# A mixture-of-experts layer on one core: the first team's token gather in two halves, one ahead of the first gate products and one behind them

## The chip, the cores and the metric

The kernel runs on one core of a Trainium2 chip. The metric is device time in microseconds, the median of the runs of one program. A profiled execution of the same program supplies the trace; its own time is shown beside its span, and it is not one of the runs of the median.

## The reference

One layer of a decoder trunk over 512 tokens of 1024 numbers, all float32: a mixing block (RG-LRU and causal pooling branches, merged and projected, added to the input), then a mixture of experts, then a gated per-layer embedding and a last norm. The change sits where the first block hands over to the experts:

```python
group_logits = uf @ w_rg + b_rg                      # 4 groups: take the best
exp_logits = (uf @ w_re + b_re).reshape(n, 4, 8)     # 8 experts in it: take the best two
...
h = jax.nn.silu(xblk @ w_gate_e[e]) * (xblk @ w_up_e[e])
return h @ w_down_e[e]                               # for each of 32 experts, 1024 -> 512 -> 1024
...
contrib = y[dest] * w_s[:, None]                     # each token: a weighted sum of its two experts
```

Every expert works only on the tokens routed to it; with 512 tokens and two choices that is 32 tokens an expert in the mean. All 32 experts' weights, 96 matrices of 1024 x 512 float32 (2 MB each), have to be read.

## The kernel before, in words

The kernel is written engine by engine: each engine's instructions stand in the order in which the code issues them, and semaphores (`wait_ge`, `then_inc`) tie the engines together. Nothing reorders them.

*Weights.* SyncE (SP) issues all weight loads, in the order of use, into nine slots of SBUF. The first nine matrices (gate and up of experts 0 to 3, down of expert 0) are loaded while the mixing block ends. After that a load waits until the products that read its slot are through: `part_used` for a quarter or half of the first gate or up products, `gate_psum`, `gate_up_psum` and `y_psum` for whole ones.

*Routing.* The 512 tokens stand in four row tiles of 128. VectorE finds each token's two experts (`route`), for the tiles 0 and 1 and then 2 and 3. TensorE sums the one-hot choices of earlier tokens (`places`), which gives each token its place within its expert. VectorE turns places into `pick` (`find_places`, `make_pick`): for each token tile a matrix of 128 tokens by 4 experts by 64 places with a one where the token goes.

*Gather.* Experts are taken in teams of four (256 places) and pairs of two. TensorE gathers a team's tokens by a product of the token rows with `pick`: out comes x transposed, `xT(k)`, for eight chunks k of 128 features. The rows stand as two fp32r parts, `rows_high` and `rows_low`, so a team takes 8 chunks x 4 tiles x 2 parts = 64 products, each with its own 128 x 128 weights (the rows) and 256 moving columns (`pick`). For the first team these come in two lots: tiles 0 and 1 while VectorE still routes tiles 2 and 3, then tiles 2 and 3. The low part of the last tile is made late, by VectorE (`rows_split`, L441); the others by GpSimd. ScalarE copies `xT` out of PSUM, scaled (L960).

*Experts.* For each pair TensorE forms gate products, up products and, after VectorE's hidden products and a transpose, down products, all plain f32 with 64 weight columns and 512 moving columns. `gather_info` fetches each place's token number and gate weight with tiny products. Between a pair's products stand the next team's gather (`gather_next`), the transposes and the down products of the pair before. `keep_busy` issues filler products that nobody reads.

Names and lines of before that matter here: all products have L1507 (`mm`); `find_places` L1275 with its steps L1279 and L1282, `make_pick` L1289, `rows_split` L441, rounds L1349, the first team's gather L1793 to L1810, `gate_or_up` L1713, refills of the first slots L585 to L599 (issued at L519).

Of the kernel before, what the change touches and what calls it, by code (L numbers as in the profile page):

```python
# [15 lines left out]
ALU = mybir.AluOpType  # L16
# [21 lines left out]
def build(nc, x, p, norm_mix_g, w_in, conv_w, conv_b, w_rg, b_rg, w_ig, b_ig, lru_lambda, w_pool, pool_scale,  # L38
# [54 lines left out]
    with ctx:  # L93
# [168 lines left out]

        def y_bank(m, h):

            return bank[h if m < PAIRS - 1 else 4 + h]
# [170 lines left out]
        def rows_split(eng, api, i):  # L436

            eng.wait_ge(rows_high_ready, i + 1)
            if i >= 1:
                eng.wait_ge(rows_psum, 2 * i)  # L440
            api.tensor_tensor(rows_low(i), h1_by_k(i), rows_high(i), ALU.subtract).then_inc(rows_low_ready, 1)  # L441
# [212 lines left out]
        def _(pool):  # L654
# [20 lines left out]
            nc.gpsimd.iota(iota[:, :], pattern=[[1, C]], base=0, channel_multiplier=0,  # L675
# [72 lines left out]
        def _(act):  # L748
# [207 lines left out]

            def copy_xT(at, k):
# [19 lines left out]
            with act.Fori(0, rounds) as r:  # L977
                n0 = act.snap(r * PAIRS)
                for k in range(KD):
                    copy_xT(n0 * 2, k)  # L980
                act.wait_ge(rounds_ready, 1)
                act.reg_load(rounds, rounds_i[0:1, 0:1])
                for team in range(TEAMS):
# [6 lines left out]
                    if team < TEAMS - 1:  # L990
                        act.wait_ge(gate_up_psum, n0 + (2 * team + 2))
                        for k in range(KD):
                            copy_xT(n0 * 2 + KD // 2 * (team + 1), k)
# [98 lines left out]
        def _(dve):  # L1092
# [55 lines left out]
            after(v.tensor_scalar(rcount[:, :], iota[:, 0:PAD], 1.0, None, ALU.add))  # L1148
            v.reciprocal(rcount[:, :], rcount[:, :]).then_inc(prm_ready, 1)
# [125 lines left out]
            def find_places(half):  # L1275
# [9 lines left out]
            def make_pick(team, at=slice(0, TT)):  # L1285

                n = at.stop - at.start
                where = place[:, TEAM * team:TEAM * (team + 1), at].rearrange("p e i -> p i e")
                v.tensor_tensor(pick[:, at, :, :], iota[:, :].unsqueeze(1).unsqueeze(1).to_broadcast([P, n, TEAM, C]),  # L1289
                                where.unsqueeze(3).to_broadcast([P, n, TEAM, C]), ALU.is_equal).then_inc(pick_ready, 1)  # L1290
# [48 lines left out]
            find_places(0)  # L1339
            row_rstd(TT - 2)  # L1340
# [604 lines left out]
```

## Time and profile before

| | us |
|---|---|
| median of 3 runs | 882.74 (882.72 to 883.56) |
| profiled execution, its own time | 881.89 |
| span of that execution, first to last instruction | 880.1 |
| TensorE busy | 834.1 (95%) |
| VectorE busy | 340.0 (39%) |
| ScalarE busy | 270.5 (31%) |
| GpSimd busy | 91.4 (10%) |
| DMA, mean over the span | 288 GB/s |

The chain that ended last is TensorE for 70% of the span and DMA for 17%. These shares are means over stages that differ: the dense block until about 345 us, the routing until 356, the experts until about 810, the embedding and the last norm after that. Times in rows are microseconds from the start of the span. A f32 product leaves two records in the trace, an fp32r or bf16 product one; fp32r is named f32 there.

### The profile page before, as it was taken

The numbers are of one execution on the slowest core, as the hardware profiler recorded it, in microseconds if no ns is written. First come the engines' busy times: TensorE is split into PE (matmuls) and PEld (weight loads), VectorE is DVE, ScalarE is ACT, GpSimd is POOL, SyncE is SP. The second block draws the span as 40 slices with busy tenths as digits, with TensorE's granted clock in tenths as the row PEclk, the third lists the DMA queues.
The fourth block names the chain that finished last, engine by engine and source line by source line (L and its number), as shares of the span: only waits on it lengthen the run. The fifth ranks groups of instructions, "written<-read, shape, count | busy, mean of one in ns | idle before, by whom it ended". The sixth has DMA issues, their size and how long they took to land.

```text
span 880.1 us, 10387 instructions
## 1 busy us (share of the span) xinstructions
PE 834.1 (95%) x4297; PEld 523.1 (59%) x4297; DVE 340.0 (39%) x484; ACT 270.5 (31%) x393; POOL 91.4 (10%) x68
## 2 busy tenths in 40 slices
PE   7999999999999999999999999989899797789996
PEld 5888888788888888536535354353353353333686
DVE  7899449962652615411020120101101202005765
ACT  7666347733332236202020200101001001000777
POOL 3436370000000003000000000000000000001000
PEclk9999999999999999999999999999899999999998
DMA  8222222211525766799999999999999999999902
GB/s 241 102 85 96 96 95 96 96 49 49 190 96 203 293 269 265 289 426 425 398 425 432 426 427 428 425 428 430 428 428 426 428 426 429 428 421 363 355 5 95
DMA packets 45192, 253.33 MB, mean 288 GB/s; under 512 B 8853, under 2 KB 9945, under 8 KB 31834
## 3 DMA queue, kind: packets, MB, share of 16 engines
q1 hardware_dynamic: 42696, 248.21, 69.5%
q0 software_dynamic: 2304, 4.20, 1.2%
q8 instruction: 34, 0.56, 0.3%
q10 hardware_dynamic: 146, 0.27, 0.1%
q14 instruction: 12, 0.10, 0.0%
HBM read 246.37 MB, written 10.49 MB: 292 GB/s over the span
## 4 chain that ended last, share of the span: by engine, by line
PE 70%; DMA 17%; SPq 5%; DVE 4%; ACT 3%; issue 2%; DVEq 0%; ACTq 0%
PE bank L1507 68%; DMA ring<-in_w_down_e_dram 14%; DMA ring<-in_w_ple_gate_dram 2%; SPq L519 1%; SPq L630 1%; DVE ring L1178 1%; DVE ring L1158 1%; PE bank L1761 1%; SPq L532 1%; DMA ring<-in_w_in_dram 1%; ACT ring_rounded L414 0%; PE bank L1864 0%; SPq L527 0%; PE bank L1580 0%; ACT ring L799 0%
## 5 line engine op out<-in xcount | busy, mean ns | idle before, releaser
L1507 PE MATMUL bank<-ring_rounded,ring_rounded 128*128 128x512 f32 (+1 forms) x696 | 244.4, 389 | 0.2 <-DVE ring_rounded L1169 0.2
L1507 PE MATMUL bank<-r_rounded,ring_rounded 128*128 128x512 f32 (+1 forms) x744 | 234.4, 389 | 0.4 <-DVE ring_rounded L1113 0.4
L1507 PEld LDWEIGHTS bank<-r_rounded,ring_rounded 128*128 128x128 f32 x744 | 138.9, 188 | 30.2 <-DVE ring_rounded L1113 0.6
L1507 PEld LDWEIGHTS bank<-ring_rounded,ring_rounded 128*128 128x128 f32 x696 | 130.5, 188 | 27.8 <-issue 0.7
L1507 PE MATMUL bank<-ring,gain 128*64 128x512 f32 x472 | 119.7, 612 | 17.4 <-issue 16.1
L1507 PE MATMUL bank<-ring,hT 128*64 128x512 f32 x400 | 111.0, 617 | 6.3 <-DMA ring<-in_w_down_e_dram 6.3
L1507 PE MATMUL bank<-ring,junk 128*64 128x512 f32 x472 | 115.5, 592 | 0.0
L1507 PEld LDWEIGHTS bank<-ring,gain 128*64 128x64 f32 x472 | 36.8, 140 | 84.2 <-issue 81.7
L974 ACT ACTIVATE r<-bank,factor 128x512 f32<-128x512 f32 x16 | 11.0, 687 | 233.0 <-PE bank L1507 233.0
L1507 PEld LDWEIGHTS bank<-ring,junk 128*64 128x64 f32 x472 | 37.9, 137 | 70.9 <-issue 70.8
L1386 DVE TENSOR_SCALAR r<-bank,factor 128x512 f32<-128x512 f32 x16 | 12.0, 751 | 154.6 <-PE bank L1507 154.6
L419 DVE TENSOR_TENSOR ring_rounded<-ring,ring_rounded 128x2048 fp32r<-128x2048 f32 x21 | 49.0, 2342 | 54.5 <-ACT ring_rounded L414 54.5
L1507 PEld LDWEIGHTS bank<-ring,hT 128*64 128x64 f32 x400 | 34.6, 142 | 52.6 <-issue 46.1
L1507 PEld LDWEIGHTS bank<-pick,r_rounded 128*128 128x128 f32 x512 | 61.9, 192 | 6.5 <-issue 5.7
L414 ACT ACTIVATE ring_rounded<-ring 128x2048 fp32r<-128x2048 f32 x28 | 53.4, 1912 | 38.1 <-DMA ring<-in_w_in_dram 12.2
L1507 PE MATMUL bank<-pick,r_rounded 128*128 128x256 f32 x512 | 63.7, 285 | 0.6 <-DVE pick L1289 0.6
L738 POOL DMA_INDIRECT expert_rows<-r,row_i x16 | 16.6, 1034 | 447.3 <-DVE r L1386 447.3
L1507 PE MATMUL bank<-ring_rounded,r_rounded 128*128 128x512 f32 (+1 forms) x152 | 57.0, 379 | 0.0
L1380 DVE SCALAR_TENSOR_TENSOR sig<-bank,factor,sig 128x512 f32<-128x512 f32 x16 | 12.0, 751 | 107.1 <-PE bank L1507 107.1
L969 ACT ACTIVATE sig<-bank,factor 128x512 f32<-128x512 f32 x16 | 11.0, 687 | 121.7 <-PE bank L1507 113.9
L1376 DVE SCALAR_TENSOR_TENSOR sig<-bank,factor,sig 128x512 f32<-128x512 f32 x16 | 12.0, 750 | 90.0 <-ACT sig L969 90.0
L1507 PE MATMUL bank<-r,hT 128*64 128x512 f32 x80 | 37.0, 617 | 4.7 <-DMA ring<-in_w_down_e_dram 4.7
(239 smaller groups left out, 775.1 us busy)
## 6 DMA issues: line engine op xcount, KB each, us to landing
ring<-in_w_up_e_dram SPq DMA_DIRECT2D x29, 2048.0 KB, 29.6
ring<-in_w_gate_e_dram SPq DMA_DIRECT2D x24, 2048.0 KB, 27.8
ring<-in_w_down_e_dram SPq DMA_DIRECT2D x22, 2048.0 KB, 31.4
ring<-in_w_in_dram SPq DMA_DIRECT2D x18, 1024.0 KB, 7.3
r<-in_w_gate_e_dram SPq DMA_DIRECT2D x5, 2048.0 KB, 25.7
r<-in_w_down_e_dram SPq DMA_DIRECT2D x4, 2048.0 KB, 33.6
ring<-in_w_down_e_dram SPq DMA_DIRECT2D x7, 1024.0 KB, 29.8
ring<-in_w_up_e_dram SPq DMA_DIRECT2D x6, 1024.0 KB, 10.8
```

Of the source, the lines that this page charges most:

```text
L414: nc.scalar.activation(high_half(n, h), whole_half(n, h), ACT.Copy).then_inc(high_ready, 1)
L419: api.tensor_tensor(low_half(n, h), whole_half(n, h), high_half(n, h), ALU.subtract).then_inc(low_ready[low_engine[n, h]], 1)
L519: sp.dma_start(expert_slots[n % LEAD][:, part], src[:, part]).then_inc(landed_, 16)
L532: sp.dma_start(diag[64 * odd:64 * odd + 64, :, w, 64 * odd:64 * odd + 64], src[0].rearrange("(c two) i j -> two i c j", two=2)[odd]).then_ ...
L630: sp.dma_start(wple, w_ple[0].rearrange("(k p) n -> p k n", p=P)).then_inc(wple_in, 16)
L738: nc.gpsimd.indirect_dma_start(out=y_rows, out_offset=bass.IndirectOffsetOnAxis(ap=row_i[:, m:m + 1], axis=0), in_=yrow(m), in_offset=None ...
L969: nc.scalar.activation(sig[:, :], bank[2][:, :], ACT.Sigmoid, scale=factor[:, m, 1:2]).then_inc(sig_ready, 1)
L974: nc.scalar.activation(yrow(m)[:, HALF:D], y_bank(m, 1)[:, :], ACT.Copy, scale=factor[:, m, 0:1]).then_inc(y_stored, 1)
L1376: v.scalar_tensor_tensor(out=sig[:, :], in0=bank[2][:, :], scalar=factor[:, m, 1:2], in1=sig[:, :], op0=ALU.mult, op1=ALU.mult).then_inc(g ...
L1380: v.scalar_tensor_tensor(out=sig[:, :], in0=bank[3][:, :], scalar=factor[:, m, 1:2], in1=sig[:, :], op0=ALU.mult, op1=ALU.mult).then_inc(h ...
L1386: v.tensor_scalar(yrow(m)[:, 0:HALF], y_bank(m, 0)[:, :], factor[:, m, 0:1], None, ALU.mult).then_inc(y_stored, 1)
L1507: return nc.tensor.matmul(*a, **k)
```

## The change

1. The first team's gather is split by pairs of experts. Products of the first pair and of the second pair have 128 moving columns each, and each goes to two banks of its own (`first_bank`). For the tiles 0 and 1 both pairs stand where the gather stood; for the tiles 2 and 3 the first pair stands there, and the second pair behind the first gate products and the info products. Four filler products between the two lots go.
2. `pick` of the tiles 2 and 3 is made in two halves, the second after the number of rounds. VectorE waits for the whole first gather before it overwrites `pick` for team 1.
3. ScalarE copies the first pair's `xT` and then the second's, in pieces half as wide; counters of `xT_psum`, `xT_ready` and `pick_ready` follow.
4. Places are counted from one (the iota starts at 1), so the step that subtracted one goes, and an add ahead of a reciprocal at the kernel's start.
5. The low part of the last row tile is made in two steps, chunks 0 to 3 and 4 to 7.

```diff
+        GATHERED = KD // 2 * (TEAMS + 1)
+        def first_bank(pair, k):
+            return bank[4 + 2 * pair + k // 4][:, k % 4 * 2 * C:(k % 4 + 1) * 2 * C]
...
-        def rows_split(eng, api, i):
+        def rows_split(eng, api, i, ks=slice(0, KD)):
...
-            nc.gpsimd.iota(iota[:, :], pattern=[[1, C]], base=0, channel_multiplier=0,
+            nc.gpsimd.iota(iota[:, :], pattern=[[1, C]], base=1, channel_multiplier=0,
...
+            def copy_first_xT(at, pair, k):
+                act.wait_ge(xT_psum, at + (pair * KD // 2 + 2 * (k // 4) + 2))
+                experts = slice(pair * 2 * C, (pair + 1) * 2 * C)
+                nc.scalar.activation(xT(k)[:, experts], first_bank(pair, k), ACT.Copy,
+                                     scale=gain_col[:, k:k + 1]).then_inc(xT_ready, 1)
...
                 for k in range(KD):
-                    copy_xT(n0 * 2, k)
+                    copy_first_xT(gathered, 0, k)
                 act.wait_ge(rounds_ready, 1)
                 act.reg_load(rounds, rounds_i[0:1, 0:1])
+                for k in range(KD):
+                    copy_first_xT(gathered, 1, k)
...
-            after(v.tensor_scalar(rcount[:, :], iota[:, 0:PAD], 1.0, None, ALU.add))
-            v.reciprocal(rcount[:, :], rcount[:, :]).then_inc(prm_ready, 1)
+            v.reciprocal(rcount[:, :], iota[:, 0:PAD]).then_inc(prm_ready, 1)
...
-                after(v.scalar_tensor_tensor(out=cand[:, at, :],
+                after(v.scalar_tensor_tensor(out=place[:, 0:NE, at].rearrange("p e i -> p i e"),
...
-                after(v.tensor_scalar(place[:, 0:NE, at].rearrange("p e i -> p i e"), cand[:, at, :], -1.0, None, ALU.add))
-                make_pick(0, at)
...
             find_places(0)
+            make_pick(0, slice(0, 2))
...
             find_places(1)
+            make_pick(0, slice(2, TT), 0, 2)
             dve.wait_ge(rows_low_ready, TT - 1)
-            rows_split(dve, v, TT - 1)
+            rows_split(dve, v, TT - 1, slice(0, KD // 2))
+            rows_split(dve, v, TT - 1, slice(KD // 2, KD))
             after(v.tensor_reduce(t4[:, 0, 0:1], bank[2][:, 4 * NE:5 * NE], AX.X, ALU.max))
             v.tensor_scalar(rounds_i[:, :], t4[:, 0, 0:1], 1.0 / C, 0.5 - 0.5 / C, ALU.mult, ALU.add).then_inc(rounds_ready, 1)
+            make_pick(0, slice(2, TT), 2, TEAM)
...
+                    if team == 0:
+                        dve.wait_ge(xT_psum, r * GATHERED + KD)
...
+            def gather_first(pair, k, i, parts=(rows_high, rows_low), stop=False):
+                for part in parts:
+                    ins = mm(first_bank(pair, k), part(i)[:, k, :],
+                             pick[:, i, 2 * pair:2 * pair + 2, :].rearrange("p e c -> p (e c)"),
+                             start=(i == 0 and k % 4 == 0 and part is rows_high), stop=(stop and k % 4 == 3 and part is rows_low))
+                return ins
...
-                for k in range(KD):
-                    for i in range(2):
-                        gather_k(bank[4 + k // 2], k, i, start=(i == 0 and k % 2 == 0), stop=False)
-                keep_busy(4)
+                for pair in range(2):
+                    for k in range(KD):
+                        for i in range(2):
+                            gather_first(pair, k, i)
                 places(1)
                 keep_busy(12)
...
                 for k in range(KD):
-                    gather_k(bank[4 + k // 2], k, TT - 2, start=False, stop=False)
-                    gather_k(bank[4 + k // 2], k, TT - 1, (rows_high,), start=False, stop=False)
-                pe.wait_ge(rows_low_ready, TT)
+                    gather_first(0, k, TT - 2)
+                    gather_first(0, k, TT - 1, (rows_high,))
                 for k in range(KD):
-                    ins = gather_k(bank[4 + k // 2], k, TT - 1, (rows_low,), start=False, stop=(k % 2 == 1))
-                    if k % 2 == 1:
-                        ins.then_inc(xT_psum, 1)
+                    if k % 4 == 0:
+                        pe.wait_ge(rows_low_ready, TT + k // 4)
+                    ins = gather_first(0, k, TT - 1, (rows_low,), stop=True)
+                    if k % 4 == 3:
+                        ins.then_inc(xT_psum, 2)
                 pe.wait_ge(rounds_ready, 1)
-                gate_or_up(r, n0, 0, 0)
+                gate_or_up(r, n0, x0, 0, 0)
...
                 gather_info(0)
                 gather_info(1)
-                gate_or_up(r, n0, 0, 1)
+                pe.wait_ge(pick_ready, r * (TEAMS + 2) + 3)
+                for k in range(KD):
+                    gather_first(1, k, TT - 2)
+                    ins = gather_first(1, k, TT - 1, stop=True)
+                    if k % 4 == 3:
+                        ins.then_inc(xT_psum, 2)
+                gate_or_up(r, n0, x0, 0, 1)
```

On TensorE, at the end of the gather's first lot (tiles 0 and 1; `r_rounded_58` and the other rounded names are the high and low parts of the rows, `routed_bf` the one-hot choices, `before,ones` the fillers), before:

```order
L1507 MATMUL bank<-pick,r_rounded_58 128x256
L1507 MATMUL bank<-pick,r_rounded_57 128x256
L1507 MATMUL bank<-before,ones 128x128 x4
L1507 MATMUL bank<-routed_bf,before 128x32
L1507 MATMUL bank<-routed_bf,ones 128x32 x2
```

and in the changed kernel:

```order
L1530 MATMUL bank<-pick,r_rounded_58 128x128
L1530 MATMUL bank<-pick,r_rounded_57 128x128
L1530 MATMUL bank<-routed_bf,before 128x32
L1530 MATMUL bank<-routed_bf,ones 128x32 x2
L1530 MATMUL bank<-routed_bf,before 128x32
```

The gather products ahead of these rows are 32 before and 64 now, half as wide; the four fillers ahead of the places are gone.

On TensorE, behind the first gate products (`ring,gain` and `ring,junk` are gate or up products, `info,pick` the info products), before:

```order
L1507 MATMUL bank<-ring,junk 64x512 x2
L1507 MATMUL bank<-info,pick 64x3 x16
L1711 ISA
L1507 MATMUL bank<-ring,gain 64x512 x8
L1507 MATMUL bank<-ring,junk 64x512 x8
```

and in the changed kernel, where "..." stands for 30 more gather products:

```order
L1530 MATMUL bank<-ring,junk 64x512 x2
L1530 MATMUL bank<-info,pick 64x3 x16
L1849 REGISTER_ALU
L1530 MATMUL bank<-pick,r_rounded_58 128x128
L1530 MATMUL bank<-pick,r_rounded_57 128x128
...
L1742 ISA
L1530 MATMUL bank<-ring,gain 64x512 x8
L1530 MATMUL bank<-ring,junk 64x512 x8
```

The second pair's 32 products of the tiles 2 and 3 now stand between the info products and the up products.

On VectorE, from the one-hot choices of the tiles 2 and 3 to the number of rounds, before:

```order
L1272 TENSOR_TENSOR routed_bf<-sig,hT 128x64
L1273 TENSOR_TENSOR sig<-sig,hT 128x64
L1343 TENSOR_TENSOR g<-lg,t 128x16
L1344 TENSOR_TENSOR t<-t 128x4
L1279 SCALAR_TENSOR_TENSOR sig<-bank,sig 128x64
L1282 TENSOR_SCALAR place<-sig 128x2x32
L1289 TENSOR_TENSOR pick<-iota,place 128x512
L441 TENSOR_TENSOR r_rounded_57<-r,r_rounded_58 128x1024
L1348 TENSOR_REDUCE t<-bank 128x1
L1349 TENSOR_SCALAR rounds_i<-t 128x1
```

and in the changed kernel:

```order
L1288 TENSOR_TENSOR routed_bf<-sig,hT 128x64
L1289 TENSOR_TENSOR sig<-sig,hT 128x64
L1359 TENSOR_TENSOR g<-lg,t 128x16
L1360 TENSOR_TENSOR t<-t 128x4
L1295 SCALAR_TENSOR_TENSOR place<-bank,sig 128x2x32
L1303 TENSOR_TENSOR pick<-iota,place 128x2x128
L447 TENSOR_TENSOR r_rounded_57<-r,r_rounded_58 128x512 x2
L1366 TENSOR_REDUCE t<-bank 128x1
L1367 TENSOR_SCALAR rounds_i<-t 128x1
L1303 TENSOR_TENSOR pick<-iota,place 128x2x128
```

The place is written by one step, the pick ahead of the split has half its columns, and its other half stands behind the rounds.

## Rows read from the trace of the kernel before

**Rows 1.** Chain that ended last, whole span: start us, us, what.

```profile
218.66 106.60 PE bank L1507 x468
...
332.89 0.88 PE bank L1580 x8
...
355.09 0.24 DVE place L1282
355.35 0.70 DVE pick L1289
356.10 22.34 PE bank L1507 x143
...
523.17 31.41 DMA ring<-in_w_down_e_dram
```

**Rows 2.** Stretches: busy us and instructions by engine, granted clock, DMA share, rate.

```profile
core 0: us, PE busy (x) PEld busy (x) DVE busy (x) ACT busy (x) POOL busy (x), PEclk, DMA share, GB/s
358.30:363.30 5.00, 5.00 (x32) 2.87 (x33) 2.17 (x11) 3.03 (x8) 0.00 (x0) 1.00 0.08 19
364.00:372.00 8.00, 8.00 (x68) 3.38 (x66) 2.27 (x6) 1.97 (x2) 0.00 (x0) 1.00 0.96 357
372.00:434.00 62.00, 62.00 (x374) 31.71 (x370) 7.41 (x13) 5.42 (x11) 1.18 (x1) 1.00 1.01 424
434.00:438.00 4.00, 4.00 (x22) 1.62 (x20) 1.36 (x2) 0.69 (x1) 0.97 (x1) 1.00 0.85 295
440.00:800.00 360.00, 330.71 (x1830) 145.87 (x1828) 50.14 (x86) 35.36 (x73) 11.58 (x12) 0.98 1.01 427
```

**Rows 3.** Timeline of SP's issues: start us, us, line, out<-in, count.

```profile
362.10 0.33 SPq L519 DMA_DIRECT2D ring<-in_w_down_e_dram  x1
...
434.54 0.33 SPq L512 DMA_DIRECT2D ring<-in_w_gate_e_dram  x1
```

**Rows 4.** Who TensorE waited for, 356 to 523 us: total us, times, longest.

```profile
PE bank L1507 <- DVE pick L1289: 0.6, 1, 0.6
```

**Rows 5.** Timeline of TensorE: start us, us, line, out<-in, weights, moving, count [idle before].

```profile
349.26 4.08 PE L1507 MATMUL bank<-pick,r_rounded 128*128 128x256 f32 x32
...
354.36 0.19 PE L1507 MATMUL bank<-routed_bf,before 128*128 128x32 bf16 x1 [0.78 <-DVE routed_bf L1272]
...
360.12 3.65 PE L1507 MATMUL bank<-ring,gain 128*64 128x512 f32 x16
...
367.04 1.05 PE L1507 MATMUL bank<-info,pick 128*64 128x3 f32 x32
...
396.37 7.94 PE L1507 MATMUL bank<-pick,r_rounded 128*128 128x256 f32 x64
```

**Rows 6.** The page's costliest groups: count, busy us, mean ns of one, idle before.

```profile
L1507 PEld LDWEIGHTS bank<-pick,r_rounded 128*128 128x128 f32 x512 | 61.9, 192 | 6.5 <-issue 5.7
...
L1507 PE MATMUL bank<-pick,r_rounded 128*128 128x256 f32 x512 | 63.7, 285 | 0.6 <-DVE pick L1289 0.6
```

**Rows 7.** Timeline of weight loads, the last logit products.

```profile
348.59 0.52 PEld L1507 LDWEIGHTS bank<-fold,hT 100*128 100x128 f32 x4 [0.79 <-ACT hT L947]
```

**Rows 8.** Timeline of VectorE, from the last pick of team 0 on.

```profile
355.35 0.69 DVE L1289 TENSOR_TENSOR pick<-iota,place 128x512 fp32r<-128x512 f32 x1
355.96 2.13 DVE L441 TENSOR_TENSOR r_rounded<-r,r_rounded 128x1024 fp32r<-128x1024 f32 x1
...
358.23 0.15 DVE L1349 TENSOR_SCALAR rounds_i<-t 128x1 int32<-128x1 f32 x1
...
368.53 1.22 DVE L1289 TENSOR_TENSOR pick<-iota,place 128x1024 fp32r<-128x1024 f32 x1
```

**Rows 9.** Timeline of ScalarE, the first copies of the gathered tokens.

```profile
359.51 1.57 ACT L960 ACTIVATE gain<-bank,gain_col 128x256 f32<-128x256 f32 x4 [3.34 <-PE bank L1507]
```

**Rows 10.** Timeline of VectorE near the kernel's start.

```profile
24.91 0.17 DVE L1148 TENSOR_SCALAR rcount<-iota 128x16 f32<-128x16 f32 x1
...
27.90 0.75 DVE L1158 SCALAR_TENSOR_TENSOR ring<-bank,prm,ring 128x511 f32<-128x511 f32 x1 [0.39 <-ACT ring L799]
```

More of the change, by code:

```diff
@@ L992, in _ @@
                         for k in range(KD):
-                            copy_xT(n0 * 2 + KD // 2 * (team + 1), k)
+                            copy_xT(gathered + KD // 2 * (team + 2), k)
                     if team >= 1:
@@ L1278, in find_places, with make_pick @@
                 dve.wait_ge(routed_ready, 2 * half + 2)
-                after(v.scalar_tensor_tensor(out=cand[:, at, :],
+                after(v.scalar_tensor_tensor(out=place[:, 0:NE, at].rearrange("p e i -> p i e"),
                                              in0=bank[2][:, 2 * half * NE:2 * (half + 1) * NE].rearrange("p (i e) -> p i e", i=2),
                                              scalar=1.0, in1=routed[:, at, :], op0=ALU.add, op1=ALU.mult))
-                after(v.tensor_scalar(place[:, 0:NE, at].rearrange("p e i -> p i e"), cand[:, at, :], -1.0, None, ALU.add))
-                make_pick(0, at)
-            def make_pick(team, at=slice(0, TT)):
+            def make_pick(team, at=slice(0, TT), first=0, last=TEAM):
                 n = at.stop - at.start
-                where = place[:, TEAM * team:TEAM * (team + 1), at].rearrange("p e i -> p i e")
-                v.tensor_tensor(pick[:, at, :, :], iota[:, :].unsqueeze(1).unsqueeze(1).to_broadcast([P, n, TEAM, C]),
-                                where.unsqueeze(3).to_broadcast([P, n, TEAM, C]), ALU.is_equal).then_inc(pick_ready, 1)
+                where = place[:, TEAM * team + first:TEAM * team + last, at].rearrange("p e i -> p i e")
+                v.tensor_tensor(pick[:, at, first:last, :],
+                                iota[:, :].unsqueeze(1).unsqueeze(1).to_broadcast([P, n, last - first, C]),
+                                where.unsqueeze(3).to_broadcast([P, n, last - first, C]), ALU.is_equal).then_inc(pick_ready, 1)
             for t, (kind, c) in enumerate(tiles):
@@ L1711, in wait_landed, with gate_or_up @@
                 pe.wait_ge(slot_full[n % LEAD], r * round_ + first)
-            def gate_or_up(r, n0, m, which, midway=None):
+            def gate_or_up(r, n0, x0, m, which, midway=None):
                 experts = (2 * m, 2 * m + 1)
@@ L1722, in gate_or_up @@
                 for k in range(KD):
-                    if which == 0 and m % 2 == 0:
-                        pe.wait_ge(xT_ready, n0 * 4 + (4 * m + k + 1))
+                    if which == 0 and (m % 2 == 0 or m == 1):
+                        pe.wait_ge(xT_ready, x0 + ((0, KD)[m] if m < 2 else 4 * m + KD) + k + 1)
                     for e in experts:
@@ L1733, in gate_or_up, with down @@
                 ins.then_inc(gate_up_psum if which else gate_psum, 1)
-            def down(r, n0, m):
+            def down(r, n0, x0, m):
                 experts = (2 * m, 2 * m + 1)
@@ L1763, in transpose_hidden, with team_info @@
                 ins.then_inc(hT_psum, 1)
-            def team_info(n0, team):
-                pe.wait_ge(xT_ready, n0 * 4 + (KD * team + KD))
+            def team_info(n0, x0, team):
+                pe.wait_ge(xT_ready, x0 + KD * (team + 2))
                 pe.wait_ge(row_ready, n0 + 2 * team)
@@ L1772, in gather_next @@
             def gather_next(r, n0, team):
-                pe.wait_ge(pick_ready, r * (TEAMS + 1) + (team + 3))
+                pe.wait_ge(pick_ready, r * (TEAMS + 2) + (team + 4))
                 pe.wait_ge(row_ready, n0 + (2 * team + 2))
@@ L1826, in _ @@
                     if team >= 2:
-                        team_info(n0, team)
+                        team_info(n0, x0, team)
                         transpose_hidden(n0, 2 * team - 1)
-                    gate_or_up(r, n0, 2 * team, 0)
+                    gate_or_up(r, n0, x0, 2 * team, 0)
                     if last:
@@ L1832, in _ @@
                     if team == 1:
[L1833 to L1834 removed]
+                        team_info(n0, x0, team)
+                    gate_or_up(r, n0, x0, 2 * team, 1)
                     if not last:
                         gather_next(r, n0, team)
[L1837 removed]
+                    down(r, n0, x0, 2 * team - 1)
                     transpose_hidden(n0, 2 * team)
[L1839 removed]
+                    gate_or_up(r, n0, x0, 2 * team + 1, 0)
                     if last:
                         keep_busy(24, 7)
[L1842 removed]
+                    gate_or_up(r, n0, x0, 2 * team + 1, 1)
                     if not last:
[L1844 removed]
+                        down(r, n0, x0, 2 * team)
                 transpose_hidden(n0, PAIRS - 1)
[L1846 to L1847 removed]
+                down(r, n0, x0, PAIRS - 2)
+                down(r, n0, x0, PAIRS - 1)
             rounds = pe.value_load(rounds_i[0:1, 0:1], min_val=1, max_val=S // C)
[L1850 removed]
+            pe.wait_ge(xT_ready, rounds * (2 * GATHERED))
             pe.wait_ge(p_in, 16)
```

29 lines of the change are left out of this document (12 added, 17 removed).

## The prediction

> **What bounds the kernel now.** I read first the chain of waits [rows 1], then a table of stretches with the DMA's share and rate [rows 2], then the issues of weight loads [rows 3]. The expert stage moves 96 matrices of 2 MB through nine slots. Nine are loaded ahead, and the DMA then stands nearly still from 358.3 to 363.3 us (19 GB/s), because no slot is free. The first slots come free with the first gate products of experts 0 and 1, and the first refill is issued at 362.10 [rows 3]. From 364 to 434 the DMA runs at 357 and then 424 GB/s against a steady 428; one hole follows, 434 to 438 at 295, worth 4 x (1 - 295/428) = 1.2 us; after it the rate stays at 427 until 800 [rows 2]. That hole ends with the issue at 434.54, which waited for the down products of experts 2 and 3 [rows 3]. From there the DMA is never short of free slots, and TensorE is what waits: the first wait for weights in the chain is at 523.17 [rows 1].
>
> So before 434.5 TensorE sets the clock and after it the DMA does, and the DMA has a fixed number of bytes left then. The end moves by as much as that release at 434.5 moves, call it Y. An earlier first refill with a later release at 434.5 only makes the hole longer. TensorE has nothing to give on the way: from 356 to 523 it waits once, 0.6 us for the pick at the start [rows 4]. Y is therefore the change in TensorE's time from the gather to that release, all of it on the path.
>
> Ahead of it stands a short chain [rows 1, 5]: VectorE's routing of the last two token rows, its one-hot sums on TensorE (the "places", 354.36), VectorE's place and pick, then 32 gather products from 356.10, the first gate product at 360.12.
>
> **The change part by part.** The gather of the first team now has 128 moving columns where it had 256, so its 64 products become 128. Each still loads a full 128-column weight tile of its own. All hangs on what one such product takes, c. The trace has no fp32r product with fewer than 256 columns, so I bound c from both sides.
> - With 256 columns one takes (7.94 - 0.28)/63 = 0.12 us: 64 in 7.94 us, of which the last one's own 285 ns are no spacing [rows 5, 6]. The long stretch of 512-column products takes 106.60/468 = 0.228 each [rows 1]. From 256 to 512 that is 0.42 ns a column, so 128 columns would stream in 0.12 - 0.054 = 0.067 us: the lower end.
> - The weights do not shrink with the columns. The logit products have 36 moving columns and the same 128-column f32 weights, and their four loads still stand (0.52 - 0.19)/3 = 0.11 us apart, 192 ns being one load of that width [rows 6, 7]. The transposes, 128 columns against 128-column f32 weights, take 0.88/8 = 0.11 each [rows 1].
> - Those logit products are plain f32, and two of them leave four records, so each needs two loads, 2 x 0.11 = 0.22 us. Should narrow fp32r products be run as plain f32 ones are, that is the upper end.
>
> I take c = 0.11, the transposes' row: same columns, same weight width, same four-byte type. A product of half the columns would then save 0.01 of its 0.12 us.
>
> *First two rows of tokens, both pairs.* 64 products where there were 32, starting at 349.26 as before (TensorE, not the pick, decides that start, so the earlier first pick gains nothing). 64 x 0.11 = 7.04, end 356.30. Before, 32 x 0.12 brought it to 353.1, four filler products followed, and TensorE then waited 0.78 us for the routing; the places started at 354.36 [rows 5]. That cover of 1.26 us (the four fillers are taken out) is used up: the places start 1.94 us later, and behind them VectorE's whole chain. What was hidden is now on the path.
>
> *Place in one step.* VectorE writes place straight from the product; the step at 355.09 goes, 355.35 - 355.09 = -0.26 us [rows 1].
>
> *Half a pick.* 1024 columns take 1.22 us, 512 take 0.69 [rows 8], so 256 take 0.69 - 0.27 = 0.42: -0.27. The pick lands 1.94 - 0.53 = 1.41 us later, at 357.5.
>
> *Second half of the gather, first pair.* Still 32 products at 0.11 instead of 0.12, 31 spacings: -0.4. The low halves of the last row are made in two steps of 2.13/2 = 1.07 us each [rows 8], done at 359.7; the products that need them start after 24 x 0.11 at 360.2, so this split gains nothing while c is 0.11. ScalarE's copies are half as wide (four took 1.57 [rows 9]); the first needs the 28th product instead of the 26th, and ends about when TensorE is through. Gate products start 1.41 - 0.4 = 1.0 us later, near 361.1.
>
> *Second pair behind the gate products.* 32 products that were not there: 32 x 0.11 = +3.52 us between the info products and the up products. Nothing hides them, since TensorE is the clock here. The up products, their releases and all later ones move by 1.0 + 3.5.
>
> *Waits that are new.* VectorE now waits for the second gather before it makes team 1's pick; queued behind are that pick (1.22) and the hidden products of experts 0 and 1. ScalarE copies the second pair, eight at no more than 0.39 us each [rows 9], ahead of its first sigmoid. All of that is wanted only when the up products are through, and those take as long as the gate products did, 367.04 - 360.12 = 6.9 us [rows 5]; without that cover ScalarE's eight copies would cost up to 3.1. SP and GpSimd issue the same rows in the same order. The add that goes ahead of the reciprocal took 0.17 us at 24.91, and VectorE idles 0.39 us for ScalarE soon behind it [rows 10]: nothing.
>
> Sum: +1.94 - 0.26 - 0.27 - 0.4 + 3.52 = +4.5 us. The profiled execution took 881.89 us (span 880.1 and 1.8 around it), so it would take 886.4; the median of the runs shown is 0.85 us above it, 882.74, so the forecast is 887.2 us. With c at the 256-column 0.12 the terms are +2.6 - 0.5 + 0 + 3.8 = +5.9 and 888.6.
>
> **The rivals.**
> A, *weights come fast and columns count* (c = 0.067): the first 64 products take 4.3 us and end at 353.6, ahead of the routing, so the places stand at 354.36. The pick lands at 355.5. The low halves are then the last thing, 357.7, rounds follow at 358.1 [rows 8], gate products start near 358.3, 1.8 us early, and the second pair gives back 32 x 0.067 = 2.1. Y = +0.3: 883.0, not slower to be measured. It decides if c is under about 0.08, where the first 64 still fit the cover. For it: 512 against 256 columns does scale. Against: the 36-column products do not.
> The Trainium skill, "TensorE: Matmul & The Clock Gate", section "Back-to-back issue gap", puts sustained loads and products of 128 columns at about 81 ns a product; by that figure, as an estimate, the first 64 would end 0.1 us past the cover and the sum would be +0.9. The logit loads at 0.11 are what stands against it here [rows 7].
>
> B, *narrow fp32r products run in two passes* (c = 0.22): 14.1 us for the first 64 put the places 9.0 late, the picks take 0.5 off, the next 32 add 3.1 and the second pair 7.0: +18.6, 901.3. For it: plain f32 products in this trace do need two. Against: fp32r at 256 and 512 columns does not.
>
> C, *only the first refill counts*: the DMA has work enough in hand at 434.5, the second pair's 3.5 us hide, and the end moves by 1.0: 883.7. Against it stands the hole at 434, which shows that nothing is in hand there. If A and C held together, the end would be 1.8 us earlier, 880.9: the one way to faster that I find.
>
> **How the numbers follow.** The forecast gets 0.71 (886 to 889 by itself), A 0.11, B 0.08, C 0.06, A with C 0.04. Low is 882.8, which takes in A and C, high 889.5; B and the faster case are left out, 0.12. A measurement of this kernel tells no difference under about 0.2%, 1.8 us. Faster: 0.04. Same: A and C, 0.17. Slower: the forecast and B, 0.79.
>
> **What would show it.** The spacing of the 128-column gather products: 0.11, or 0.067, or 0.22. The first places product near 356.3 instead of 354.36, with TensorE busy up to it. The first gate product near 361.1, and 32 gather products of 3.5 us between info and up. The DMA still for about 6 us instead of 5, and a new hole, at most as long as the second gather's 3.5 us, between the refills that the gate products set free and those of the up products. The release that stood at 434.5 near 439. The forecast is wrong if those 64 products end before the routing does, or if the release moves and the end does not.

## The result and the profile after

The changed kernel takes 887.85 us (median of five runs, 887.46 to 891.35) where the kernel before, beside it, takes 882.74 (882.58 to 883.56): 1.0070 of the time before, 95% interval 1.0059 to 1.0081, 5.1 us slower. Five more runs later gave 888.24, and 1.0061 (1.0048 to 1.0074). The profiled execution took 887.85, its span 886.1 against 880.1.

The timeline of TensorE after the change, from the last logit products to the up products (start us, us, engine, line, operation, out<-in, weights, moving, count; it answers to [rows 5]):

```profile
349.88 7.34 PE L1530 MATMUL bank<-pick,r_rounded 128*128 128x128 f32 x64
357.06 0.19 PE L1530 MATMUL bank<-routed_bf,before 128*128 128x32 bf16 x1
...
358.32 3.79 PE L1530 MATMUL bank<-pick,r_rounded 128*128 128x128 f32 x32
362.12 3.65 PE L1530 MATMUL bank<-ring,gain 128*64 128x512 f32 x16
365.61 3.60 PE L1530 MATMUL bank<-ring,junk 128*64 128x512 f32 x16
369.04 1.05 PE L1530 MATMUL bank<-info,pick 128*64 128x3 f32 x32
370.02 3.79 PE L1530 MATMUL bank<-pick,r_rounded 128*128 128x128 f32 x32
373.74 3.65 PE L1530 MATMUL bank<-ring,gain 128*64 128x512 f32 x16
```

Read it from the top. The first 64 gather products take 7.34 us, so one takes (7.34 - 0.27)/63 = 0.112 us, 0.27 being the last one's own length. The places product behind them has no idle time in brackets: before, TensorE waited 0.78 us there for VectorE's routing [rows 5]; now the routing waits for TensorE. Behind the info products stands the second pair's gather, 32 products, and the up products begin 4.70 us after the info products where they began 0.90 after them, at 367.94 behind 367.04 [rows 5]:

```profile
367.94 3.63 PE L1507 MATMUL bank<-ring,gain 128*64 128x512 f32 x16
```

The chain of waits in the same stretch (start us, us, what; "issue" is time in which the engine waited for nothing that the profile shows), which answers to [rows 1]:

```profile
349.21 8.30 PE bank L1530 x83
357.51 0.02 issue
357.54 0.28 DVE place L1295
357.82 0.02 issue
357.84 0.44 DVE pick L1303
358.28 0.04 issue
358.32 3.79 PE bank L1530 x32
```

Before, the chain came to the places over VectorE's routing, whose last step is the first of these lines:

```profile
354.07 0.24 DVE routed_bf L1272
354.36 0.45 PE bank L1507 x11
```

The routing on VectorE has left the chain: after the change it goes over TensorE from 349.21 to 357.51, then a short place and a short pick on VectorE, and TensorE again.

VectorE there (the column in brackets is the idle time before, and who ended it; it answers to [rows 8]):

```profile
357.54 0.27 DVE L1295 SCALAR_TENSOR_TENSOR place<-bank,sig 128x64 f32<-128x64 f32 x1 [2.32 <-PE bank L1530]
357.84 0.43 DVE L1303 TENSOR_TENSOR pick<-iota,place 128x256 fp32r<-128x256 f32 x1
358.18 2.18 DVE L447 TENSOR_TENSOR r_rounded<-r,r_rounded 128x512 fp32r<-128x512 f32 x2
...
373.85 1.23 DVE L1303 TENSOR_TENSOR pick<-iota,place 128x1024 fp32r<-128x1024 f32 x1 [3.23 <-PE bank L1530]
```

VectorE idles 2.32 us ahead of the place: that is the routing, done and waiting. The new wait ahead of team 1's pick is 3.23 us, and nobody waits for it: TensorE's list of waits from 356 to 530 us is empty.

The DMA's stretches (busy us and instructions of TensorE's products, its weight loads, VectorE, ScalarE and GpSimd, then TensorE's granted clock, DMA share, GB/s), which answer to [rows 2]:

```profile
358.30:364.60 6.30, 6.27 (x44) 4.56 (x46) 4.74 (x15) 2.18 (x8) 0.00 (x0) 1.00 0.09 38
364.60:376.00 11.40, 11.40 (x98) 6.88 (x96) 1.70 (x5) 3.28 (x9) 0.00 (x0) 1.00 0.93 333
376.00:379.00 3.00, 3.00 (x18) 1.00 (x16) 0.75 (x1) 0.98 (x2) 0.00 (x0) 1.00 0.52 183
379.00:438.00 59.00, 59.00 (x360) 30.79 (x358) 7.41 (x13) 5.43 (x11) 1.18 (x1) 1.00 1.00 416
438.00:444.00 6.00, 6.00 (x32) 2.20 (x29) 1.36 (x2) 0.69 (x1) 0.98 (x1) 1.00 0.78 279
444.00:804.00 360.00, 330.30 (x1828) 145.84 (x1826) 48.30 (x86) 35.39 (x73) 11.59 (x12) 0.98 1.01 427
```

The DMA stands nearly still for 6.3 us instead of 5.0, runs at a lower rate behind that (333 GB/s, and 357 before), has a new hole at 376 to 379 (half busy), and a longer one at 438 to 444. From 444 on it is at the 427 GB/s of before. SP's issues say the same (they answer to [rows 3]):

```profile
364.10 0.33 SPq L526 DMA_DIRECT2D ring<-in_w_down_e_dram  x1
...
440.37 0.33 SPq L519 DMA_DIRECT2D ring<-in_w_gate_e_dram  x1
```

The first refill is 2.0 us later, the release that stood at 434.54 is 5.8 us later, and the span is 6.0 us longer. Of these, 0.6 us are there when the first gather product starts (349.88 against 349.26 [rows 5]). They are not the change's: the kernel before with small edits behind that point starts it anywhere from 349.70 to 350.24, so the trace of before is an early one. From here on stretches are therefore counted from the first gather product.

| from the first gather product | before | after | forecast | measured |
|---|---|---|---|---|
| to the places | 5.10 | 7.18 | +1.94 | +2.08 |
| places to second lot | 1.74 | 1.26 | -0.53 | -0.48 |
| second lot to gate products | 4.02 | 3.80 | -0.4 | -0.22 |
| gate to info products | 6.92 | 6.92 | 0 | 0 |
| info to up products | 0.90 | 4.70 | +3.52 | +3.80 |
| up products to the release | 66.60 | 66.63 | 0 | +0.03 |
| sum | 85.28 | 90.49 | +4.5 | +5.21 |

### The profile page after: what moved, and what is told of

The parts are those of the page before. It is cut to its first block, busy times and chain, and to the rows that moved or that the text cites. A ratio compares the mean times of both kernels' runs of the same rounds, so it can differ in the third digit from the quotient of the medians.

```text
span 886.1 us, 10526 instructions
## 1 busy us (share of the span) xinstructions
PE 840.5 (95%) x4357; PEld 530.8 (60%) x4357; DVE 340.4 (38%) x484; ACT 272.1 (31%) x401; POOL 92.3 (10%) x68
## 4 chain that ended last, share of the span: by engine, by line
PE 74%; DMA 17%; SPq 3%; ACT 2%; issue 2%; DVE 2%; DVEq 0%; ACTq 0%
PE bank L1530 72%; DMA ring<-in_w_down_e_dram 15%; DMA ring<-in_w_ple_gate_dram 2%; SPq L526 1%; SPq L637 1%; PE bank L1792 1%; DMA ring<-in_w_up_b_dram 1%; ACT ring_rounded L420 0%; PE bank L1902 0%; PE bank L1603 0%; DMA gain<-in_norm_mix_g_dram 0%; DVE ring_rounded L1130 0%; ACT r_rounded L777 0%; PE bank L1543 0%; ACT ring_rounded L1019 0%
## 5 line engine op out<-in xcount | busy, mean ns | idle before, releaser
L1530 PEld LDWEIGHTS bank<-pick,r_rounded 128*128 128x128 f32 x576 | 68.7, 192 | 6.0 <-issue 5.7
L1530 PE MATMUL bank<-pick,r_rounded 128*128 128x256 f32 (+1 forms) x576 | 70.5, 283 | 0.1
```

What stands on the lines that cost most here:

```text
L1530: return nc.tensor.matmul(*a, **k)
```

## The experiments

**The second pair's place, without the rest of the change.** Theory: TensorE is the clock up to the release at 434.5 and the DMA behind it, so whatever TensorE does more ahead of the release lands at the end, and whatever it does more behind it is free. Rival C: only the first refill counts.

```diff
                 gather_info(0)
                 gather_info(1)
+                keep_busy(64)
                 gate_or_up(r, n0, 0, 1)
```

> The kernel before with 64 filler products of 128 columns (bf16, some 0.055 us each as the fillers of the kernel before show, 3.5 us in all) between the info products and the first up products: the place where the changed kernel has its second gather, and nothing else of the change. Theory (TensorE is the clock up to the release that stands at 434.5, the DMA after it): that release near 438.1, the end 3.5 us later, 886.3. Rival C (only the first refill counts): the first refill stays at 362.1 and the time at 882.7.

Measured: 886.32 us against 882.54, ratio 1.0039 (1.0026 to 1.0052), +3.8. TensorE's timeline in that run:

```profile
367.83 1.05 PE L1507 MATMUL bank<-info,pick 128*64 128x3 f32 x32
368.81 3.75 PE L1507 MATMUL bank<-before,ones 128*128 128x128 bf16 x64
372.49 3.65 PE L1507 MATMUL bank<-ring,gain 128*64 128x512 f32 x16
```

and SP's issue behind the release:

```profile
439.11 0.33 SPq L512 DMA_DIRECT2D ring<-in_w_gate_e_dram  x1
```

Info to up products: 4.66 us where the kernel before has 0.90, so the 64 fillers cost 3.76, and the end moved by as much. The release is 89.06 us behind the first gather product (350.05), 3.78 more than in the kernel before. Rival C falls.

**The same 64 products behind the release.**

```diff
                 if which == 1 and m >= 1:
                     pe.wait_ge(hT_ready, n0 + m)
+                if which == 1 and m == 5:
+                    keep_busy(64)
```

> The kernel before with the same 64 filler products ahead of the up products of experts 10 and 11, behind the release at 434.5. Theory: from there the DMA decides, TensorE has time in hand, and the end stays at 882.7 within 0.5 us. Rival (TensorE decides everywhere, so any 3.5 us of products cost 3.5): 886.3. The second rival: the fillers delay releases there and the DMA loses part of them, 883.5 to 885.

Measured: 882.92 (eleven runs), ratio 1.0006 (0.9997 to 1.0015): +0.4, not to be told from nothing. The products are there, in TensorE's timeline:

```profile
494.88 3.75 PE L1507 MATMUL bank<-before,ones 128*128 128x128 bf16 x64
```

and the DMA does not notice them, in the stretches (the last two columns are its share and rate):

```profile
444.00:800.00 356.00, 332.58 (x1874) 148.22 (x1872) 48.99 (x85) 34.64 (x72) 11.55 (x12) 0.97 1.01 427
```

The same 3.75 us of TensorE cost 3.8 us at 369 and nothing at 495. The border that the prediction drew at 434.5 lies between the two, and these runs place it no closer: at 495 TensorE does not wait for anything either, but the DMA stays at its full rate.

**Half a first lot.** The first lot holds the first pair alone, with the four fillers of before behind it.

```diff
-                for pair in range(2):
-                    for k in range(KD):
-                        for i in range(2):
-                            gather_first(pair, k, i)
+                for k in range(KD):
+                    for i in range(2):
+                        gather_first(0, k, i)
+                keep_busy(4)
...
-                             start=(i == 0 and k % 4 == 0 and part is rows_high), ...
+                             start=(i == 2 * pair and k % 4 == 0 and part is rows_high), ...
```

> The changed kernel with only the first pair's products in the first lot (32 of 128 columns instead of 64), and the four fillers of the kernel before back behind them; it leaves out the first two rows of tokens of experts 2 and 3. Theory (the first 64 products outlast the routing by 2.1 us and all of that reaches the end): the places go back by about 2 us, to where they stood before, and the end with them, 885.7 to 885.9. Rival (the first lot's delay is swallowed on the way, and the second lot alone makes the loss): the places go back, the end stays at 887.8.

> The changed kernel with only the first pair's products in the first lot, once more (first two rows of tokens of experts 2 and 3 left out), since its six times fell in two groups, near 885.5 and near 890. Theory: the lower group stands 2.1 to 2.3 us under the changed kernel, and the upper group is the same execution with a stretch of lower granted clock behind 800, where TensorE decides again. Rival: the two groups differ ahead of the release, in the first lot or in the routing.

> The changed kernel with only the first pair's products in the first lot (first two rows of tokens of experts 2 and 3 left out), one more execution with a trace: six of its twelve times lie near 885.5 to 887, six near 890 to 891, and both traces so far are of the lower group. If this one is of the upper group, theory: TensorE's granted clock stands at half in a stretch where TensorE decides, behind 800. Rival: a release ahead of 444 is late. If it is of the lower group, the cause of the upper one stays open.

The traces agree with the theory, the medians do not tell. TensorE in the first of them:

```profile
349.78 3.77 PE L1530 MATMUL bank<-pick,r_rounded 128*128 128x128 f32 x32
353.39 0.40 PE L1530 MATMUL bank<-before,ones 128*128 128x128 bf16 x4
354.88 0.19 PE L1530 MATMUL bank<-routed_bf,before 128*128 128x32 bf16 x1 [1.10 <-DVE routed_bf L1288]
```

SP's issue behind the release is at 438.19. From the first gather product to the places it is 5.10 us, as in the kernel before, and the wait for the routing is back (1.10 us). To the release it is 88.41 us against 90.49 in the changed kernel: all 2.08 us arrive. The spans of the three traced executions are 883.8, 884.3 and 884.0 against 886.1 and 886.5 of the changed kernel. But the medians of two series of six runs are 888.01 and 888.61, since the times fall in two groups, 884.7 to 887.2 and 889.6 to 890.9. All three traces are of the lower one. What makes the upper group was not seen: the granted clock of its runs is 0.981 to 0.985, that of the lower group 0.983 to 0.989, which overlaps. Two of the changed kernel's own ten times (889.01 and 891.35) may be of the same kind, and one of its six with the exchange below (889.39). Of the kernel before, the 59 times beside the runs of the experiments went no higher than 884.4. So the traces show that the first lot's 2.1 us reach the release and the end of the span, and why some executions of the split kernels take 3 to 5 us more stays open.

**Without most of the second pair's gather.**

```diff
-                for k in range(KD):
-                    gather_first(1, k, TT - 2)
+                for k in (3, 7):
                     ins = gather_first(1, k, TT - 1, stop=True)
-                    if k % 4 == 3:
-                        ins.then_inc(xT_psum, 2)
+                    ins.then_inc(xT_psum, 2)
```

> The changed kernel with 4 instead of 32 products in the second pair's gather behind the gate products; it leaves out 28 products of the last two rows of tokens for experts 2 and 3. Theory (one for one): 28 x 0.112 = 3.1 us off the changed kernel's 887.85, 884.7, and the release at 440.3 about 3.1 us earlier. Rival C (those products are hidden by the DMA's work in hand, the loss is the late first refill): 887.8, with the release earlier and the DMA's rate lower behind it.

Measured: 884.84, 3.0 under the changed kernel's 887.85 (3.1 expected). TensorE's timeline:

```profile
368.98 1.05 PE L1530 MATMUL bank<-info,pick 128*64 128x3 f32 x32
369.96 0.66 PE L1530 MATMUL bank<-pick,r_rounded 128*128 128x128 f32 x4
```

SP's issue behind the release is at 437.17 instead of 440.37, 3.2 us earlier: one for one.

**What paces a narrow product.** The 0.112 us could be the load of the weights, as the prediction held, or a slower rate for narrow moving operands that happens to give the same. Six blocks of 16 products tell them apart.

```diff
-                keep_busy(4)
+                for wide, cols in ((128, 256), (128, 128), (128, 64), (64, 256), (64, 128), (64, 64)):
+                    for n in range(16):
+                        mm(bank[3][0:wide, 0:cols], rows_high(n // 8)[:, n % 8, 0:wide], ..., start=True, stop=True)
```

> The kernel before with its four fillers behind the first 32 gather products replaced by six blocks of 16 fp32r products each, of rounded rows against picks, into a spare bank (nothing reads them): weights x moving columns 128x256, 128x128, 128x64, 64x256, 64x128, 64x64. It is read by the spacing inside each block. Theory (the load of 128-column four-byte weights sets the pace below 256 moving columns): 0.12, 0.11, 0.11 with 128-column weights; with 64-column weights 0.12, then about 0.067 for 128 columns and no more than that for 64. Rival B in a milder form (moving columns under 256 run at half the rate, and 0.11 for 128 is their streaming): 0.12, 0.11, about 0.06 with 128-column weights, and the same three figures with 64-column weights. The end moves by what the blocks take beyond the 1.26 us of cover, some 7 to 8 us.

The groups of TensorE's instructions there by shape (weights, moving, count, busy us, mean ns of one):

```profile
L1507 PE MATMUL bank<-pick,r_rounded 128*64 128x256 f32 x16 | 3.5, 403 | 0.0
L1507 PE MATMUL bank<-pick,r_rounded 128*128 128x64 f32 x16 | 1.9, 275 | 0.0
L1507 PE MATMUL bank<-pick,r_rounded 128*128 128x128 f32 x16 | 1.9, 272 | 0.0
...
L1507 PE MATMUL bank<-pick,r_rounded 128*64 128x64 f32 x16 | 1.1, 221 | 0.0
```

The same time in stretches (busy us and instructions of TensorE, granted clock, DMA share, GB/s; those under way at a stretch's edge count too):

```profile
355.68:357.37 1.69, 1.69 (x18) 1.00 1.00 412
357.43:359.12 1.69, 1.69 (x17) 1.00 0.75 315
359.28:362.39 3.11, 3.11 (x17) 0.52 0.04 18
362.39:362.80 0.41, 0.41 (x5) 0.51 0.00 0
362.82:363.52 0.70, 0.70 (x14) 1.00 0.00 0
```

With 128-column weights, 128 and 64 moving columns take the same, (1.9 - 0.27)/15 = 0.11 us each. With 64-column weights, 64 moving columns take (1.1 - 0.22)/15 = 0.059, half of it. So for these narrow products the load of the weights sets the pace, and it goes by their columns. The milder form of rival B falls: at half the rate for narrow operands, 64 columns would have taken 0.06 with wide weights too. The block of 256 columns against 64-column weights fell into a stretch at half the clock (0.52, 1.2 GHz), where it took (3.5 - 0.40)/15 = 0.21; it says nothing of that shape at 2.4 GHz. Against 64-column weights, 128 moving columns took 0.06 as well: the last twelve products of their block are at full clock again, in the 0.70 us from 362.82 to 363.52. That is half of the 0.11 that the same columns take with wide weights, and under the 0.067 that the prediction had as its lower end.

The run also repeats the reading of the path: from the first gather product the places stand at 14.63 us instead of 5.10, the release at 94.82 instead of 85.28, both 9.5 later, and its one time is 892.37 beside 882.65. Some 7 to 8 had been expected; 16 products at 0.21 instead of 0.12 make 1.4 of the difference.

**The change's small edits alone.** Places counted from one in one step, and the last two rows' picks made tile by tile with all four experts, in the kernel before.

```diff
...
             find_places(1)
+            make_pick(0, slice(2, 3))
+            make_pick(0, slice(3, TT))
...
                 for k in range(KD):
                     gather_k(bank[4 + k // 2], k, TT - 2, start=False, stop=False)
+                pe.wait_ge(pick_ready, r * (TEAMS + 2) + 3)
+                for k in range(KD):
                     gather_k(bank[4 + k // 2], k, TT - 1, (rows_high,), start=False, stop=False)
```

> The kernel before with what the change has without its split by pairs: places counted from one in a single step (-0.26), and the last two rows' picks made tile by tile, each with all four experts, the third row's gather products of 256 columns behind the first of them (-0.27). Theory: first gate products 0.53 us earlier, and all of it at the end: 882.2 where the kernel before takes 882.74. Rival: the low halves of the last row, which VectorE makes behind both picks, come up as the next thing waited for, and no more than 0.1 to 0.2 us arrive: 882.6.

Measured: 882.14 against 882.65 (eleven and seventeen runs), ratio 0.9991 (0.9982 to 1.0000): -0.5, at the edge of what can be told. The trace is sharper: places to second lot 1.26 us instead of 1.74, second lot to gate products 4.02 as before, first gather product to release 84.80 instead of 85.28. So -0.48, all of it at the release; the low halves don't come up behind it, and that rival falls.

**The changed kernel once more.**

> The changed kernel once more, for a second trace and more times, since its times lay up to 3.5 us above its median and those of the run with half a first lot up to 5 us, where the kernel before stays within 1 us. Theory: median 887.5 to 888, release near 440, and if the profiled execution is one of the long ones, the time is lost behind the release, in a stretch with a lower granted clock. Rival: the long ones lose it ahead of 364, in the gather.

Measured: 888.24 (887.76 to 888.67), release at 440.77. None of these five is a long one, so the part on the long executions was not tested.

**Is it that release?** One exchange on TensorE: the down products of experts 2 and 3 go ahead of the gather for experts 8 to 11. TensorE does the same work; only that release comes earlier, in the kernel before, with the small edits, and in the changed kernel.

```diff
+                    if team == 1:
+                        down(r, n0, 1)
                     if not last:
                         gather_next(r, n0, team)
-                    down(r, n0, 2 * team - 1)
+                    if team >= 2:
+                        down(r, n0, 2 * team - 1)
```

> The kernel before with one exchange on TensorE: the down products of experts 2 and 3 stand ahead of the gather for experts 8 to 11 instead of behind it, so that the release that stood at 434.5 comes some 7.9 us earlier, near 426.6; nothing else moves. Theory (that release makes the hole of 434 to 438 and so the end): the hole goes, 4 x (1 - 295/428) + 6 x (1 - 412/428) = 1.4 us at most, 881.3 to 881.6 where the kernel before takes 882.7. Rival (the hole is only a hollow that the DMA makes up later, or the first refills alone decide): 882.7.

> That exchange together with single-step places from one and the last two rows' picks tile by tile (the run before of these two edits measured -0.5 us). Theory: both add up, since without the hole the end follows the first refill, 880.9 to 881.1. Rival: with the release early the half microsecond ahead of the gate products is swallowed, and the time is that of the exchange alone, 881.4.

> The changed kernel with the same exchange. If the release that the change moves to 440 is what costs the time, its hole (438 to 444 at 279 GB/s, 6 x (1 - 279/428) = 2.1 us) goes: 885.7 to 886. What is then left of the loss against the kernel before with the exchange, some 4.3 us, is the later first refill (2) and the hole between the refills behind the second gather (377 to 379). Rival (the loss is made ahead of 364, in the late first refill, and at the end, not at the release): 887.8 to 888.2, no change.

Measured, against 882.53 of before: in the kernel before 881.64 (ratio 0.9993, 0.9985 to 1.0002), with the small edits 881.02 (0.9986, 0.9977 to 0.9995), in the changed kernel 886.04 (1.0053, 1.0038 to 1.0068). The DMA's stretches in the first of the three:

```profile
434.00:438.00 4.00, 4.00 (x25) 2.15 (x25) 0.69 (x1) 0.00 (x0) 0.00 (x0) 1.00 1.02 423
438.00:444.00 6.00, 6.00 (x32) 2.01 (x28) 0.75 (x1) 0.69 (x1) 0.00 (x0) 1.00 1.01 432
```

and in the changed kernel with the exchange:

```profile
376.00:380.00 4.00, 4.00 (x22) 1.38 (x20) 0.75 (x1) 0.98 (x2) 0.00 (x0) 1.00 0.58 160
380.00:434.00 54.00, 54.00 (x314) 25.11 (x311) 8.15 (x14) 6.11 (x12) 1.26 (x2) 1.00 1.00 418
434.00:438.00 4.00, 4.00 (x36) 4.00 (x35) 0.00 (x0) 0.00 (x0) 0.90 (x1) 1.00 0.99 414
438.00:444.00 6.00, 6.00 (x39) 3.69 (x39) 0.69 (x1) 0.00 (x0) 0.00 (x0) 1.00 1.03 431
```

The hole of 434 to 438, 295 GB/s before [rows 2], is gone in the one, and that of 438 to 444, 279 GB/s after, in the other. In the kernel before this is worth 0.9 us (1.1 to 1.4 expected, and the interval reaches no change). In the changed kernel it is worth 1.8 to 2.2 (2.1 expected). What is left between the two, 886.04 - 881.64 = 4.4, is what the DMA loses earlier: by the later refills behind the gate products, and by the hole behind the second gather. In the kernel before with the exchange it runs at 364, 426 and 425 GB/s in the stretches 364 to 376, 376 to 380 and 380 to 434, in the changed kernel with it at 328, 160 and 418; at 427 GB/s these differences are worth 1.0, 2.5 and 0.9 us, 4.4 in all. So the release at 434.5 is where the loss shows in the kernel as it is, and not the only place at which it is made: with that hole mended, the refills ahead of it decide. The exchange with the small edits is faster than both kernels of the case, by 1.5 us against the one before, with an interval below 1. Whether the small edits add anything to the exchange is not shown: 881.02 stands against 881.64, and the two intervals overlap.

## Why the prediction was right or wrong

It said 887.2; the time is 887.85.

**The bound.** That the end moves by as much as the release at 434.5 was its main step, and it held. In every trace that leaves that release where the program had it, the time from its issue to the end is the same within 0.6 us (two more traces of the half first lot give 445.7):

| kernel | release us | span us | between |
|---|---|---|---|
| before | 434.54 | 880.1 | 445.6 |
| after | 440.37 | 886.1 | 445.7 |
| after, again | 440.77 | 886.5 | 445.7 |
| fillers ahead | 439.11 | 884.9 | 445.8 |
| fillers behind | 435.53 | 881.3 | 445.8 |
| half first lot | 438.19 | 883.8 | 445.6 |
| without most of the second gather | 437.17 | 883.3 | 446.1 |
| small edits alone | 434.67 | 880.4 | 445.7 |
| narrow products | 444.63 | 890.6 | 446.0 |

This alone does not single that release out, since from the up products on all of TensorE's work keeps its distance to it (66.6 us). The exchange does, most clearly in the changed kernel. It also shows the limit of the step: with the release of the kernel before at 426.96, 7.6 us earlier, the end came only 0.9 us earlier or not at all, as then the refills ahead of it decide.

**The terms.** All four had the right sign and place, and each came out between 0.05 and 0.28 us dearer than forecast; 0.7 us in sum, which is the gap between +4.5 and +5.21.
- The first lot: +1.94 forecast, +2.08 measured. A product takes 0.112 us, where 0.11 was taken; over 64 spacings that makes 0.13.
- Place and half pick: -0.53 forecast, -0.48 measured; the half pick takes 0.43.
- The second lot: -0.4 forecast, -0.22 measured. This term was mis-sized the most for its size: 31 spacings save 0.12 - 0.112 = 0.008 each and not 0.01, 0.25 in all. By the forecast's own rounded figures it is 31 x 0.01 = 0.3 and not 0.4.
- The second pair: +3.52 forecast, +3.80 measured. 32 x 0.112 is 3.58; the other 0.2 us come with one more stretch of products between the info and the up products, and the fillers in the same place show them too (64 of about 0.055 are 3.5, and 3.76 were measured). The sum had left out such a step between two stretches.

**What was costed at nothing.** The low halves in two steps: VectorE is through with them at 358.18 + 2.18 = 360.36, and the products that need them start after 24 spacings, at 358.32 + 24 x 0.112 = 361.0, so the split gains nothing, as forecast. The new wait of VectorE and ScalarE's eight copies lie beside the up products: no wait of TensorE is listed there.

**The rivals.** A and B hung on the time of a narrow product, and 0.112 decides against both; the probe shows why. The row that counted was the logit products' [rows 7], where the weights are as wide and the moving side much narrower. The Trainium skill, "TensorE: Matmul & The Clock Gate", section "LDWEIGHTS (loading the stationary operand)", has a load take as many nanoseconds as the weights have columns, over 1.2: 107 for 128 columns and 53 for 64. The measured 0.112 and 0.059 are about 5 and 10% above that. The 81 ns that the prediction took from the Trainium skill's section "Back-to-back issue gap" on the same page, with +0.9 as an estimate from it, does not hold for these products: 112 ns were measured. C falls with the two runs of fillers: the same products cost 3.8 us ahead of the release and nothing behind it. With the release moved ahead of the gather the refills before it do decide, but not the first one alone as C had it: the two kernels then lie 4.4 us apart, their first refills 1.6 (362.54 and 364.11).

**The DMA's marks.** Still for about 6 us: 6.3. A new hole between the refills: 376 to 379, half busy, so within the 3.5 us that were named. The release near 439: 440.37, of which 0.6 lie ahead of the gather.

## What to carry to other kernels

Splitting a product by its moving columns does not split its time once the load of its weights sets the pace; look in the trace for a product with the same weights and fewer columns before counting on half. Where one engine's work frees the slots that a transfer fills, find the last release that the transfer had to wait for. Here work ahead of it cost its full length and work well behind it nothing, and moving the release ahead of work that frees nothing closed the hole that it made, 1.8 to 2.2 us in the changed kernel. Work that hides behind another engine's wait is hidden only up to that wait: here 1.2 us (0.40 of fillers and 0.78 of waiting), which 32 more products used up.

## What the runs showed of the hardware

With four-byte weights of 128 columns, fp32r products of 64 and of 128 moving columns both take 0.11 us, and with 64-column weights those of 64 take 0.059. In the run of narrow products TensorE's granted clock fell to 0.52 (1.2 GHz) from about 359.3 to 362.8 us, although the engine had been busy without a gap since 349.8, and products of 128 moving columns against 64-column weights ran at 0.107 ahead of the rise and at 0.059 behind it; what set this off stays open.
